# Transposing the rows of the first norm by a transfer instead of on TensorE

## What was changed

The rows normalised for tiles 1 to 7, and those for the first tile of the second stage, are stored to a buffer `xn` in HBM and loaded back by eight transposing transfers into `hT`. The 32 transposes on TensorE stay for tile 0 alone. The modulation is done in place on `hT`, after the fifth of the eight pairs of gate sigmoids instead of after the convolution's output. The loads of the last two row blocks of tile 2 (`load_third(2)`, `load_third(3)`) are issued in front of the taps of tile 1 instead of behind them. The load of a quarter of the modulation weights into the buffer that `xb` lies in waits for the store.

```diff
--- before.py
+++ after.py
@@ -81,6 +81,7 @@
     wsc_d = dmid("wsc", [66 * P, D], BF16)
     x1_d = dmid("x1", [S, D], F32)
     h2_d = dmid("h2", [S, D], BF16)
+    xn_d = dmid("xn", [T, D], BF16)
     glu_d = dmid("glu", [4 * P, PAD + S], BF16)
     grow_d = dmid("grow", [1, D], F32)
 
@@ -198,6 +199,7 @@
     q_grow, q_gb, q_brow = sig("q_grow", 16), sig("q_gb", 16), sig("q_brow", 16)
     q_up = [sig("q_up%d" % n, 16) for n in range(NFF)]
     q_dn = [sig("q_dn%d" % i, 16) for i in range(len(DN_PARTS))]
+    q_xn, q_ht = sig("q_xn", 16), sig("q_ht", 16 * KC)
     q_hl = sig("q_hl", 16 * KC)
     q_xs = [sig("q_xs%d" % i, 16) for i in range(NXS)]
     q_out = [sig("q_out%d" % i, 16) for i in range(NXS)]
@@ -343,8 +345,15 @@
             load_front(1, s)
 
         for it in range(nt):
+            if it == 1:
+                for s in range(2, 4):
+                    load_third(s)
             for c in range(4):
                 load_taps(it, c)
+            e.wait_ge(*a_xn.at(it + 1, 3))
+            if it > 0:
+                e.wait_ge(q_ht.sem, 16 * KC * it)
+            e.dma_start(out=xn_d.rearrange("(s p) d -> p s d", p=P), in_=xb[:, :, :]).then_inc(q_xn.sem, 16)
             if it == 0:
                 e.dma_start(out=g1b[:, :], in_=brow_d.broadcast_to([P, D])).then_inc(q_brow.sem, 16)
                 for kc in range(NSUB):
@@ -352,13 +361,16 @@
                 for s in range(2):
                     load_third(s)
             if it == 1:
-                for s in range(2, 4):
-                    load_third(s)
                 for kc in range(NSUB, KC):
                     load_out_weight(kc)
             if it > 0:
                 for s in range(NSUB):
                     load_res(it - 1, s)
+
+            e.wait_ge(q_xn.sem, 16 * (it + 1))
+            for kc in range(KC):
+                e.dma_start(out=hT[(it + 1) % 2][:, kc, :], in_=xn_d[:, kc * P:(kc + 1) * P], transpose=True).then_inc(
+                    q_ht.sem, 16)
             if it == 1:
                 e.wait_ge(*v_fold.at(0, 7))
                 for i in range(2):
@@ -646,7 +658,6 @@
                 e.wait_ge(*v_wt.at(0, 3))
             for c in range(4):
                 conv(it, c, conv_bank[c])
-            transposes(it + 1)
             if it > 0:
                 mix_out(it - 1, 0)
                 mix_out(it - 1, 1)
@@ -752,6 +763,8 @@
 
             if s == 0 and it >= 3:
                 e.wait_ge(*t_rg.at(it - 3, 0))
+            if it == 2 and s == 0:
+                e.wait_ge(q_xn.sem, 16)
             e.activation(out=xb[:, s, :], in_=rows_ahead(it, s)[:, :], func=AF.Identity, scale=rs0[:, s:s + 1],
                          bias=nb0[:, s:s + 1])._wait_ge(*v_nb0.at(it, s // 2)).then_inc(a_xn.sem, 1)
 
@@ -774,12 +787,21 @@
             e.activation(out=xn2[:, s % 2, :], in_=xs[s % 2][:, :], func=AF.Identity, scale=rs2[:, r:r + 1],
                          bias=mv2[:, r, 0:1])._wait_ge(*v_nb2.at(0 if it < last - 1 else 1, 0)).then_inc(a_xn2.sem, 1)
 
+        def modulate_rows(it):
+
+            p = 1 if it < nt else 4
+            for kc in range(KC):
+                i = e.activation(out=hT[it % 2][:, kc, :], in_=hT[it % 2][:, kc, :], func=AF.Identity,
+                                 scale=modcols[:, p, kc:kc + 1], bias=modcols[:, p - 1, kc:kc + 1])
+                if kc == 0:
+                    i._wait_ge(q_ht.sem, 16 * KC * it)
+                i.then_inc(a_ht.sem, 1)
+
         def modulate(it):
-            p = 1 if it < nt else 4
             for kc in range(KC):
                 q, a = divmod(kc, 2)
                 e.activation(out=hT[it % 2][:, kc, :], in_=ps[:, banks_tr[q], :].bitcast(BF16)[:, a * T:(a + 1) * T],
-                             func=AF.Identity, scale=modcols[:, p, kc:kc + 1], bias=modcols[:, p - 1, kc:kc + 1])._wait_ge(
+                             func=AF.Identity, scale=modcols[:, 1, kc:kc + 1], bias=modcols[:, 0, kc:kc + 1])._wait_ge(
                     *t_tr.at(it, q)).then_inc(a_ht.sem, 1)
 
         def conv_out(it, c):
@@ -862,7 +884,6 @@
                 gates(it, h)
             for c in range(4):
                 conv_out(it, c)
-            modulate(it + 1)
             e.activation(out=nrm[0], in_=ps[:, bank_mean, :], func=AF.Square)._wait_ge(
                 *t_stat.at(it, 0)).then_inc(a_ms.sem, 1)
             e.activation(out=nrm[0], in_=nrm[0], func=AF.Ln, bias=eps_t[:, 0:1], scale=1.0)._wait_ge(
@@ -878,6 +899,8 @@
                 rstd(a_ln1, it - 1, 0, lnt[:, 1, :], mv1[:, :, 1], rs1[:, :], v_ln1.at(it - 1, 11))
             for j in range(3, KC):
                 gates(it, j)
+                if j == 4:
+                    modulate_rows(it + 1)
                 if it == 0 and j == 5:
                     rstd0(2, 0)
                     for s in range(2):
@@ -1268,10 +1291,10 @@
                 e.wait_ge(*t_conv.at(last, 3))
                 for n in (4, 5):
                     load_up(n)
-                e.wait_ge(*t_tr.at(nt, 3))
+                e.wait_ge(q_xn.sem, 16 * nt)
                 load_down(4)
             if 1 <= it <= 6:
-                e.wait_ge(*v_z.at(it, 7))
+                e.wait_ge(q_xn.sem, 16 * (it + 1))
                 load_quad(it - 1)
             for j in range(KC):
                 q = 2 * (j % 3)
```

## What the kernel has to compute

```python
def reference(x, c, w_ada, b_ada, w_in, w_dw_a, b_dw_a, ln_a_g, ln_a_b, w_pw_a,
              w_pool, pool_scale, w_out, ln1_g, ln1_b, w_up, w_dw_f, b_dw_f,
              w_down, ln2_g, ln2_b):
    bsz, s, _ = x.shape
    for l in range(DEPTH):
        mod = jax.nn.silu(c) @ w_ada[l] + b_ada[l]
        sh1, sc1, g1, sh2, sc2, g2 = jnp.split(mod, N_MOD, axis=-1)

        h = layer_norm(x) * (1.0 + sc1[:, None]) + sh1[:, None]
        proj = h @ w_in[l]
        a_val, a_gate, u_pool, gate_a, gate_b = jnp.split(
            proj, [COL_A_VAL, COL_A_GATE, COL_POOL, COL_GATE_A], axis=-1)

        ya = a_val * jax.nn.sigmoid(a_gate)
        ya = causal_dwconv(ya, w_dw_a[l], b_dw_a[l])
        ya = jax.nn.silu(layer_norm(ya, ln_a_g[l], ln_a_b[l]))
        ya = ya @ w_pw_a[l]

        pooled = causal_multiscale_pool(u_pool)
        yb = jnp.einsum("bsgc,gcd->bsgd", pooled, w_pool[l]).reshape(bsz, s, D_MODEL)
        yb = yb * pool_scale[l]

        merged = jax.nn.sigmoid(gate_a) * ya + jax.nn.sigmoid(gate_b) * yb
        mix = merged @ w_out[l]
        x = layer_norm(ALPHA * x + g1[:, None] * mix, ln1_g[l], ln1_b[l])

        h = layer_norm(x) * (1.0 + sc2[:, None]) + sh2[:, None]
        up = causal_dwconv(h @ w_up[l], w_dw_f[l], b_dw_f[l])
        v, gt = jnp.split(up, 2, axis=-1)
        f = (jax.nn.gelu(gt) * v) @ w_down[l]
        x = layer_norm(ALPHA * x + g2[:, None] * f, ln2_g[l], ln2_b[l])
    return x
```

## Where the time went without the edit

| | |
|---|---|
| time, median of 3 runs | 1738.0 us (1736.86 to 1738.78) |
| profiled execution | 1743.1 us; span of its slowest core 1741.6 us |
| TensorE matmul busy | 1591.3 us (91%) |
| VectorE / ScalarE / GpSimd busy | 1233.0 (71%) / 856.5 (49%) / 514.3 us (30%) |
| chain that ended last | PE 80%, DMA 10%, DVE 4%, ACT 2% |
| transposes on TensorE (L541) | 288, 219 ns each |
| transposing transfers `sb_hT<-h` | 56, median 2.8 us from issue to landing |

### Its profile

One profiled execution on the slowest core, in us unless ns is written; L12 is line 12 of the kernel. 1 busy time (PEld: TensorE's weight loads), 2 busy tenths in 40 slices (PEclk: granted clock), 3 DMA queues, 4 the chain that ended last, 5 costly groups with the idle time before them and its releaser, 6 DMA issues.

```text
span 1741.6 us, 24348 instructions; the slowest of 8 cores (1721.0 to 1741.6 us)
## 1 busy us (share of the span) xinstructions
PE 1591.3 (91%) x8387; PEld 732.3 (42%) x8528; DVE 1233.0 (71%) x1761; ACT 856.5 (49%) x1581; POOL 514.3 (30%) x735
## 2 busy tenths in 40 slices
PE   0718689999999999999979999999999999999997
PEld 0403234444444444444434444444444444444443
DVE  2204268686867777588968969779698697796986
ACT  1405253727282736363553736637447275474560
POOL 2201123232333242432321513405324144052340
PEclk9958889999999999999999999999999999999999
DMA  8992436574758585797772221222212222221101
GB/s 163 182 170 82 88 122 141 123 171 113 183 122 175 121 170 125 173 215 160 181 193 85 85 61 67 82 73 71 73 73 86 73 73 73 85 85 50 72 1 61
DMA packets 102346, 196.06 MB, mean 113 GB/s; under 512 B 39552, under 2 KB 60288, under 8 KB 100608
## 3 DMA queue, kind: packets, MB, share of 16 engines
q1 hardware_dynamic: 90112, 151.76, 31.2%
q0 software_dynamic: 7504, 38.54, 13.9%
q10 hardware_dynamic: 4608, 4.20, 0.8%
HBM read 180.53 MB, written 56.13 MB: 136 GB/s over the span
## 4 chain that ended last, share of the span: by engine, by line
PE 80%; DMA 10%; DVE 4%; ACT 2%; issue 1%; SPq 1%; POOL 0%; DVEq 0%; ACTq 0%; POOLq 0%
PE ps L691 32%; PE ps L705 17%; PE ps L553 17%; PE ps L615 6%; DMA sb_taps<-glu 4%; PE ps L592 3%; DMA glu<-sb_glu 2%; PE ps L564 2%; DMA sb_ada_b<-wada 2%; SPq L316 1%; PE ps L601 1%; PE ps L541 1%; DMA sb_xr<-x 1%; DVE sb_sc L1141 1%; DVE sb_yg L1141 1%
## 5 line engine op out<-in xcount | busy, mean ns | idle before, releaser
L691 PE MATMUL ps<-sb_hT,sb_wup 128*128 128x512 bf16 x2760 | 608.6, 380 | 8.0 <-DVE sb_sc L1141 5.0
L691 PEld LDWEIGHTS ps<-sb_hT,sb_wup 128*128 128x128 bf16 x2816 | 275.6, 98 | 339.6 <-DVE sb_sc L1141 7.3
L553 PE MATMUL ps<-sb_hT,sb_win 128*128 128x512 bf16 x1757 | 397.8, 381 | 19.5 <-DVE sb_g1b L1079 14.8
L705 PE MATMUL ps<-sb_wdn,sb_gT 128*128 128x512 bf16 x1380 | 305.2, 380 | 8.0 <-DVE sb_sc L1141 6.5
L553 PEld LDWEIGHTS ps<-sb_hT,sb_win 128*128 128x128 bf16 x1792 | 175.9, 98 | 233.4 <-DVE sb_g1b L1079 15.3
L1293 POOL TENSOR_TENSOR sb_gT<-sb_yg,sb_sc 128x512 bf16<-128x512 f32 x176 | 226.3, 1288 | 73.0 <-ACT sb_yg L901 58.8
L705 PEld LDWEIGHTS ps<-sb_wdn,sb_gT 128*128 128x128 bf16 x1408 | 138.0, 98 | 174.0 <-DVE sb_sc L1141 7.0
L1282 POOL TENSOR_TENSOR sb_mg<-sb_sc 128x512 bf16<-128x512 f32 x64 | 105.6, 1651 | 233.1 <-DVE sb_sc L1013 233.1
L915 ACT ACTIVATE sb_yg<-ps,sb_cols 128x512 f32<-128x512 f32 x176 | 137.4, 781 | 69.3 <-PE ps L691 69.0
L915 ACT ACTIVATE sb_sc<-ps,sb_cols 128x512 f32<-128x512 f32 x176 | 135.9, 772 | 44.6 <-PE ps L691 37.5
L1138 DVE SCALAR_TENSOR_TENSOR sb_sc<-ps,sb_cols,sb_sc 128x511 f32<-128x511 f32 x176 | 131.0, 744 | 27.6 <-ACT sb_stash L918 26.1
(11 more groups left out here) (106 smaller groups left out, 1514.1 us busy)
## 6 DMA issues: line engine op xcount, KB each, us to landing
sb_xr<-x SPq DMA_DIRECT2D x64, 512.0 KB, 6.7
sb_xs<-x SPq DMA_DIRECT2D x60, 512.0 KB, 4.6
sb_taps<-glu SPq DMA_DIRECT2D x128, 135.0 KB, 6.2
x<-sb_xr SPq DMA_DIRECT2D x32, 512.0 KB, 4.4
out<-sb_xs SPq DMA_DIRECT2D x32, 512.0 KB, 2.6
wsc<-wff POOLq DMA_DIRECT2D x21, 512.0 KB, 6.6
sb_win<-win POOLq DMA_DIRECT2D x14, 512.0 KB, 58.4
sb_wup<-wsc SPq DMA_DIRECT2D x14, 512.0 KB, 11.6
```

The source lines that it names most:

```text
L553: mm = e.matmul(ps[:, b, :], lhsT=win[:, k, kc, :], rhs=hT[it % 2][:, kc, :], start=(kc == 0), stop=(kc == KC - 1))
L691: mm = e.matmul(ps[:, b, :], lhsT=wup[n][:, w, kc, :], rhs=hT[0][:, kc, :], start=(kc == 0), stop=(kc == KC - 1))
L705: mm = e.matmul(ps[:, b, :], lhsT=gT[:, n, s * P:(s + 1) * P], rhs=wdn[:, n, h * 512:(h + 1) * 512], start=(n == 0), stop=(n == NFF - 1))
```

## On the chip

Run time went up by 1.4%.

The kernel became slower: 1761.4 us (median of 4 runs, 1754.5 to 1776.0) against 1738.4 us (median of 4 runs of the kernel before). The ratio is 1.0144, with a 95% interval of 1.0077 to 1.0211. Some executions fell in a slower state, mostly with one die at a lower clock; every ratio here leaves them out. The profiled execution took 1776.0 us; its slowest core, core 3, has a span of 1774.4 us. The cores now lie far apart, from 1721.1 to 1774.4 us, where before they lay between 1721.0 and 1741.6 us.

What follows compares the result with a forecast made beforehand. TensorE was taken to set the time in the first stage's middle tiles. 1738 less 12 (transposes) less 13 (reordered load) gave 1713 us, 1714 us with 1 to 2 us of contention; range 1705 to 1727 us.

Steps and rivals of the forecast that it cites:

- TensorE without the transposes: First stage's middle tiles: without the 32 transposes a tile is about 2.0 us shorter, 12 us over six tiles.
- the modulation's new place on ScalarE: Eight modulations of 0.80 us move on ScalarE and delay the next sigmoids by about 3 us, which has slack.
- the later residual rows: Residual rows queue behind the store, 6 us later, with about 4 us of slack; a tile may lose up to 1 us.
- The reordered load: Second tile: loads some 20 us earlier cut TensorE's 14.85 us idle for the gate row; 12 to 13 us kept.
- the folding might wait for the store of the rows: Second tile: weight folding moves along earlier, but its second half now waits behind the store of the normalised rows.
- The first tile counted as nothing: First tile, running against transfers: its gain and a wait for its transposed rows should cancel, so nothing is counted.
- The slack for the transposed rows: Store and eight transposing transfers need about 18 us; the modulation comes 34 us after the normalised rows, so mostly hidden.
- the contention at 1 to 2 us in all: Whole kernel: 1 to 2 us lost to contention, taking the sum from 1713 to 1714 us.
- The last tile: First stage's last tile: counted among the six after the second that each become about 2.0 us shorter.
- The strongest way to slower: First stage: added store and transposing transfers crowd out taps and residual rows, eight tiles wait 5 us more; slower 0.07.

## Afterwards

### Why the prediction was wrong

1714 us were forecast, and 1761 us measured. The main cause of the outcome is that the rows transposed by transfers came too late for ScalarE, which then held up TensorE. Two things made them late, and both are in the change as it was built. It issues the 1 MB quarter of the modulation weights in the microsecond in which the transposing transfers start, beside 2 MB of residual rows; and it puts the transposing transfers of the last tile among weight loads for the second stage. With the quarter's old wait put back the ratio to the kernel before went from 1.0146 to 0.9951, 34 us. With the last tile's rows transposed on TensorE again as well it went to 0.9841, another 19 us.

**TensorE without the transposes: right.** The forecast was 2.0 us a tile. Undisturbed tiles went from 82.22 to 80.44 us, 1.8 us. So in such a tile the modulation's new place on ScalarE and the later residual rows cost TensorE nothing that shows, as was forecast.

**The reordered load: right alone, too much in the whole.** Issuing the last two row blocks of tile 2 ahead of the taps was to give 12 to 13 us. Done alone, it gave a ratio of 0.9932, 12 us. In the changed kernel the wait for the gate row fell from 13.1 to 0.9 us on core 3 as well, but the waits for the folded weights behind it grew by 6 us. The second tile became 6.6 us shorter in the median of the cores, 10.5 us with the reordering alone. The prediction saw that the folding might wait for the store of the rows; it did not see the early quarter, without which these waits are 9.0 instead of 11 to 14 us.

**The first tile counted as nothing: perhaps too careful.** Its statistics matmuls came at 137.3 us instead of 140.3 us on core 3, and ScalarE waited only 1.2 us for its transposed rows. The size is open: over the cores they came at 132 to 138 us against 138 to 146 us before, but with the quarter's wait put back, which changes nothing in the first tile, at 135 to 142 us.

**The slack for the transposed rows: this step failed.** The prediction took 5 us for the store, eight times 1.26 us for the issues and some 3 us for the last one to land, 18 us in all, and set them against 34 us between the normalised rows and the modulation. The 1.26 us were read in the second stage, where the page of the kernel before has the DMA engines busy about two tenths of the time, and carried over to a stage where most slices have four to nine tenths. In tile 5 on core 3 the eight issues took 42.8 us, and the way from the store's issue at 565.1 us to the modulation at 616.0 us was 51 us. ScalarE missed its rows by 18 us. With the quarter out of the way the same eight took 10.0 to 12.8 us on every core in all tiles but the last, although the residual rows were still issued just ahead, and ScalarE found its rows there but for 1 to 2 us in the first tile. So the estimate and the modulation's place were right for a stretch without the quarter. The same sum held the contention at 1 to 2 us in all; on core 3 TensorE waited 52.7 us because of late rows.

**The moved wait of the quarter: overlooked.** The diff replaced a wait for the normalised branch by one for the store. The prediction doesn't mention it; the description of the change names only the new wait, not the one that went. It starts the quarter some 12 us earlier in tiles 2 to 6, and 34 us earlier in tile 1. The transfer wasn't needed so early: before, it was issued at 594.7 us in a middle tile, it landed 7.4 to 10.0 us after its issue over all cores, and the matmuls that read it came at 621.9 us.

**The last tile: not looked at.** It has no quarter, and was counted as one of those that gain 2 us. Its transposing transfers were issued beside nine loads of up- and down-projection weights, took 33 to 44 us, and also stand in the SyncE queue ahead of the stores and loads of the second stage. That these loads slowed them is shown in part only: with three of the nine held back and the quarter mended the transfers took 26 to 31 instead of 37 to 40 us, but no run took all nine away. On core 3 it lost 22 us. How much of this is the wait for rows and how much the queue held back was not separated; together, with the quarter mended, they cost 17 us on core 0 (55.2 against 38.0 us).

**The risk was named, its victims were not.** The strongest way to slower was put down as contention, with taps and residual rows as those that suffer, at 1750 us and a chance of 0.07. The taps' waits didn't grow. The transposed rows themselves suffered, and a ScalarE that works in order passed it on. A wait of 14.7 us on core 3 was also followed by slow matmuls, 6.3 us instead of 3.6 us for 16 at a granted clock of 0.50 of full up to 626 us, which no term of the sum held.

The Trainium skill, "DMA: Bandwidth & Descriptors", section "Issuing engines are not separate DMA queues", says that transfers started by different engines run on the same 16 DMA engines and interleave. The traces agree: the quarter goes by GpSimd's queue and the transposing transfers by SyncE's, yet together, with the residual rows in flight as well, the one took 12.5 to 28.0 us instead of 7.5 to 8.6 us to land on core 3 and the others up to 43 us instead of 10 us to issue. The same page, section "Queues, rings and completion order", says that a DMA engine takes turns between queues packet by packet. The page of the kernel after counts 39,040 more packets than that of the kernel before on the queue of SyncE's transfers, for some 17 MB more, and 34,944 more packets under 512 bytes in all; that small packets get a small share of such turns would fit, but no run here varied the packet size, and it stays an argument.

What stays open: why cores that run the same program differ so much (22 to 70 us of waits for rows in one execution). The tiles in which a core waits differ from core to core and from execution to execution; no run looked at what they share.

### What to carry to other kernels

A transposing transfer that replaces work of TensorE has to be costed in the stretch in which it will run: take the time to landing of a like transfer only from a stretch with the same transfers beside it, and count what else the change lets start in that stretch. When a diff moves a wait, ask which transfer now starts earlier and what it meets, even if the wait only guards a buffer. And an engine that works in order should reach the operation that needs such a transfer last of all its duties, or with more slack than the worst landing, since everything behind it stands still, too. No run here tried a later place for the modulation.

### What the runs showed of the hardware

The issue of a transposing transfer on SyncE isn't of fixed length. Without the quarter beside them eight took 10.0 to 12.8 us; beside 3 MB of other transfers a single one took up to 17.8 us on core 3 and 18.9 us on core 4, so that the queue stood still for everything behind it as well, while the plain 512 KB loads issued just ahead took under 1 us each (3.40 us for four). The Trainium skill, "Advanced Engine Details and Errata", section "X-Bar Transpose (TRN2)", says that on this chip transposing transfers are as fast as regular ones. The traces here disagree for this form: 1 MB in eight transposing transfers took 10 us to issue at best, while the plain store of the same 1 MB was issued in 0.40 us and landed after 5.2 us at best.
